# Half of the large weight slabs loaded from float32 in two stages, and stored as bfloat16 in the second of them

## What was changed

`late` is every second of the 37 slabs (the odd numbers, 18 of them). Their second use, which lies in the fourth stage (k = 2), counts as a new one: GpSimd loads it from float32 with conversion again. `keeps` takes the place of `is_new` for the stores: a late slab is stored as bfloat16 at its second use and not at its first. The other slabs, and all uses from the fifth stage on, are as before.

```diff
     seen_slab = {}
     for n, slab in enumerate(wuse):
         seen_slab.setdefault(slab, n)
+    late = [slab for slab in range(SLAB_O, NSLAB) if slab not in HOMES and slab % 2]
     is_new = [seen_slab[slab] == n and slab not in HOMES for n, slab in enumerate(wuse)]
+    keeps = [new and slab not in late for slab, new in zip(wuse, is_new)]
+    for slab in late:
+        seen_slab[slab] = wuse.index(slab, seen_slab[slab] + 1)
+        is_new[seen_slab[slab]] = keeps[seen_slab[slab]] = True
...
-        if is_new[n]:
+        if keeps[n]:
             before.setdefault(first_keep[n] if n in first_keep else w_first[n], []).append(("wkeep", n))
...
                 if n >= NSLOT:
                     is_full(pool, key)
-                    if is_new[n - NSLOT]:
-                        pool.wait_ge(kept[slot], 16 * sum(is_new[q] for q in range(slot, n, NSLOT)))
+                    if keeps[n - NSLOT]:
+                        pool.wait_ge(kept[slot], 16 * sum(keeps[q] for q in range(slot, n, NSLOT)))
                 pool.dma_start(out=wsl[slot][:, :], in_=w_d[wuse[n], :, :]).then_inc(l_wn[slot], 16)
...
-                        sp.wait_ge(kept[first_n % NSLOT], 16 * sum(is_new[q] for q in range(first_n % NSLOT, first_n + 1, NSLOT)))
-                    if n >= NSLOT and is_new[n - NSLOT]:
-                        sp.wait_ge(kept[slot], 16 * sum(is_new[q] for q in range(slot, n, NSLOT)))
+                        sp.wait_ge(kept[first_n % NSLOT], 16 * sum(keeps[q] for q in range(first_n % NSLOT, first_n + 1, NSLOT)))
+                    if n >= NSLOT and keeps[n - NSLOT]:
+                        sp.wait_ge(kept[slot], 16 * sum(keeps[q] for q in range(slot, n, NSLOT)))
                     sp.dma_start(out=wsl[slot][:, :], in_=wb_d[wuse[n], :, :]).then_inc(l_w[slot], 16)
```

## The computation

```python
h = rmsnorm(x, g_mix); p = h @ w_in                          # slabs 0-8
q_sb, k_sb, v_sb, c_q, c_kv, k_rope = split(p)
o_sb  = stick_breaking_attention(q_sb, k_sb, v_sb)           # 8 heads of 64
q  = rmsnorm(c_q, g_cq) @ w_uq;  kv = rmsnorm(c_kv, g_ckv) @ w_ukv   # slabs 13-15
o_mla = mla_attention(q_nope, rope(q_rope), k_nope, rope(k_rope), v)
x = x + concat([rmsnorm(o_sb), rmsnorm(o_mla)]) @ w_out      # slabs 9-12
u = causal_depthwise_conv(rmsnorm(x, g_ffn) @ w_up)          # slabs 16-37
x = x + (silu(gate) * val) @ w_down                          # slabs 38-48
out = rmsnorm(x, g_final)
```

## Baseline

| | |
|---|---|
| time, median of 3 (lowest to highest) | 2467.51 us (2463.31 to 2665.71) |
| profiled execution: time, span of its slowest core | 2470.14 us, 2468.6 us |
| cores, shortest to longest | 2456.8 to 2468.6 us |
| busy: TensorE, ScalarE, VectorE, GpSimd | 90%, 76%, 60%, 30% |
| chain that ended last: TensorE, VectorE, ScalarE, issue, DMA | 56%, 14%, 11%, 9%, 6% |
| granted TensorE clock, mean of the slowest core | 0.966 |
| DMA, mean over the span | 161 GB/s |

### One profiled run, no edit

How to read it: one execution, slowest core, us unless ns; L and a number is a source line. 1 busy time by engine, 2 the same in 40 slices (tenths; PEclk the granted TensorE clock), 3 DMA queues, 4 the chain that set the end, 5 groups by cost and what they waited for, 6 DMA issues and landing times.

```text
span 2468.6 us, 37393 instructions; the slowest of 8 cores (2456.8 to 2468.6 us)
## 1 busy us (share of the span) xinstructions
PE 2219.5 (90%) x10728; PEld 1005.9 (41%) x10728; DVE 1483.8 (60%) x2386; ACT 1872.9 (76%) x3648; POOL 738.3 (30%) x570
## 2 busy tenths in 40 slices
PE   6768798899999999999989899899999889999897
PEld 2333343444444444444434444444444434344243
DVE  5535466465765666655676556656675569544664
ACT  2555697578888999987585479857888879999473
POOL 3202155221441213332154214522142304220252
PEclk9888899999999999999999999999999989999899
DMA  9757899955445554345745664464543433432342
GB/s 185 219 181 189 208 210 214 266 190 173 146 146 166 165 176 140 122 140 173 239 134 162 187 225 137 142 197 152 171 141 112 146 126 106 124 102 74 117 145 86
DMA packets 178222, 397.06 MB, mean 161 GB/s; under 512 B 20960, under 2 KB 105440, under 8 KB 178016
## 3 DMA queue, kind: packets, MB, share of 16 engines
q1 hardware_dynamic: 170960, 368.97, 47.6%
q0 software_dynamic: 7056, 25.69, 6.6%
HBM read 345.29 MB, written 78.64 MB: 172 GB/s over the span
## 4 chain that ended last, share of the span: by engine, by line
PE 56%; DVE 14%; ACT 11%; issue 9%; DMA 6%; SPq 3%; POOL 1%; DVEq 0%; ACTq 0%; POOLq 0%
PE pb L58 56%; DVE yb L70 6%; ACT eb L61 3%; ACT yb L61 3%; ACT a_sb L61 2%; DMA ob<-w_all 2%; DVE lks L64 1%; DVE ob L70 1%; DMA q_s<-stg 1%; DVE x L70 1%; DMA q_n<-stg 1%; DVE hb L70 1%; DVE yb L67 1%; ACT ml_sb L61 1%; ACT sp_sb L61 1%
## 5 line engine op out<-in xcount | busy, mean ns | idle before, releaser
L58 PE MATMUL pb<-hb,wsl 128*128 128x512 bf16 x3712 | 910.1, 383 | 67.3 <-DVE yb L70 33.1
L61 ACT ACTIVATE a_sb<-pb 128x512 bf16<-128x512 f32 (+2 forms) x1152 | 636.5, 587 | 173.1 <-PE pb L58 161.2
L70 DVE SCALAR_TENSOR_TENSOR yb<-pb,cf_sb,yb 128x511 f32<-128x511 f32 x704 | 525.8, 748 | 216.9 <-ACT yb L61 193.2
L64 DVE TENSOR_TENSOR lks<-lks,sp_sb 128x512 bf16<-128x512 bf16 (+2 forms) x576 | 323.2, 566 | 472.1 <-PE pb L58 460.7
L58 PEld LDWEIGHTS pb<-hb,wsl 128*128 128x128 bf16 x3712 | 355.0, 98 | 498.0 <-DVE yb L70 62.2
L58 PE MATMUL pb<-a_sb,vq 128*128 128x512 bf16 (+3 forms) x1280 | 429.5, 351 | 9.4 <-DVE ob L73 5.9
L64 POOL TENSOR_TENSOR yb<-yb 128x512 f32<-128x512 f32 x176 | 235.8, 1340 | 568.2 <-DVE yb L64 472.9
L58 PE MATMUL pb<-gt,wsl 128*128 128x512 bf16 x1408 | 355.1, 383 | 42.5 <-POOL gt L64 18.9
L61 ACT ACTIVATE e_sb<-pb 128x512 f32<-128x512 f32 (+2 forms) x576 | 336.0, 583 | 62.3 <-PE pb L58 61.4
L61 ACT ACTIVATE sp_sb<-e_sb 128x512 bf16<-128x512 f32 (+2 forms) x576 | 356.1, 618 | 28.1 <-DVE lks L64 27.3
L64 POOL TENSOR_TENSOR gt<-yb,sg 128x512 bf16<-128x512 f32 x176 | 204.5, 1162 | 296.2 <-ACT sg L61 291.8
(11 more groups left out here) (77 smaller groups left out, 2120.3 us busy)
## 6 DMA issues: line engine op xcount, KB each, us to landing
wsl<-wb SPq DMA_DIRECT2D x331, 512.0 KB, 3.8
xr<-x SPq DMA_DIRECT2D x72, 512.0 KB, 4.9
wsl<-w_all POOLq DMA_DIRECT2D x44, 512.0 KB, 10.8
wb<-wsl SPq DMA_DIRECT2D x44, 512.0 KB, 11.2
out<-x SPq DMA_DIRECT2D x32, 512.0 KB, 3.8
vq<-v_s SPq DMA_DIRECT2D x80, 192.0 KB, 3.5
vq<-v_m SPq DMA_DIRECT2D x80, 192.0 KB, 3.2
kq<-k_s SPq DMA_DIRECT2D x80, 128.0 KB, 3.2
```

The lines of the kernel that those rows point to most:

```text
L58: return self.at(self.eng.matmul(*args, **kw))
L61: return self.at(self.eng.activation(**kw))
L64: return self.at(self.eng.tensor_tensor(**kw))
L70: return self.at(self.eng.scalar_tensor_tensor(**kw))
```

## Timing with the edit

The edit hardly moved the run time (+0.39%).

The change makes the kernel slightly slower: ratio to the kernel before 1.0039, 95% interval 1.0023 to 1.0056, which is 9.6 us of 2467.5. The profiled execution took 2478.54 us, its span is 2477.0 us (before: 2470.14 and 2468.6). The plain medians of the eight executions of each, 2521.27 and 2504.65 us, hold executions in which one half of the chip ran at a lower clock; the ratio leaves those out.

A forecast was written before the change was run, and what follows sets the result against it. The prediction took TensorE to set the end. It counted 15 us saved in the third stage and 5 us paid in the fourth, 10 us net: 2457 us, range 2436 to 2476, within 2% at 0.96.

The forecast's parts named there:

- the end is set by TensorE: Whole kernel: TensorE sets the end, with matmuls 56% of the chain of waits.
- TensorE's 30 us of idle time in the third stage: Third stage, 250 to 500 us: TensorE idles 35.0 us, about 30 us of it the price of the crowded stage.
- 12 to 18 us come back: Third stage: taking out 18 stores, about 30 us of transfer time, returns 12 to 18 us of the 30.
- the fourth stage has room for about 60 us more of transfer time: Fourth stage: about 60 us of added transfer time brings the DMA share near 0.7, no saturation.
- GpSimd's order and the query store cost 3 to 8 us: Fourth stage: later gate products on GpSimd and a query store in heavier traffic cost 3 to 8 us together.
- The delayed query store: Fourth stage: the query store, 3.16 us on the chain, meets heavier traffic; part of the 3 to 8 us.
- the gate products of the feed-forward part: Fourth stage, GpSimd: a block's gate product stands behind a wait for a later matmul group; part of 3 to 8 us.
- The strongest way to the other side: Loads hold up GpSimd and sync queue; fourth stage idles 20 us more, third returns 5: 2483 us; no chance given.

## Review

### Why the prediction was wrong

The main cause of the measured outcome: the 18 converting loads that GpSimd issues in the fourth stage cost about 15 us, some 10 to 20 by the intervals (with the stores moved and these loads kept as bfloat16 loads of the sync engine, the kernel took 0.9977 of the time before; with the loads added it took 1.0039), while moving the stores gives back only 5.7 us. The added loads by themselves, with all stores where they had been, made it 1.0053. The forecast was 2457 us, 10 us faster; it became 9.6 us slower.

- **That the end is set by TensorE, and that the change acts in the third and the fourth stage.** Right. Nearly all of the difference between the two traces lay in five stretches of TensorE's work, between 273 and 726 us; its matmuls come in the same order in both, so they can be compared one by one, here as the median of six cores.
- **That TensorE's 30 us of idle time in the third stage are the price of the full DMA queues, and that of the 30 us of transfer time taken out with the stores 12 to 18 us come back.** This step failed. The transfers did thin out: in 350 to 400 us the DMA share fell from 1.01 to 0.87. But TensorE's busy time there went from 46.16 to 46.43 us of 50, and the wait for a float32 slab at 465 us, 4.5 to 7.3 us before, was still 4.5 to 7.4 us. With the 18 stores left out and nothing else done, the kernel gained 4 us (ratio 0.9983, interval 0.9964 to 1.0001); with them moved, 5.7 us. Most of it is one wait: ScalarE needed a staging tile near 280 us, and the store of projected queries from it landed sooner, which took 40 matmuls from 25.9 to 20.1 us. TensorE's idle time in a stretch of high DMA share had been put down to that share; only the part behind a transfer that the removed ones had delayed could come back. Before the change, on the slowest core, TensorE waited in that stage 15.2 us for staging tiles, 6.3 us for a float32 slab, 6.3 us for GpSimd's gate products and some 10 us for other engines' results.
- **That the fourth stage has room for about 60 us more of transfer time.** Right as to size: the mean share over 500 to 820 us rose from 0.52 to 0.67 on the slowest cores, it was 0.80 in 650 to 700 us, and TensorE was busy there for 49.48 us of 50. The 18 stores in that stage cost nothing visible.
- **That GpSimd's order and the query store cost 3 to 8 us.** This term was too small, 13 to 15 us were measured, and half of its mechanism was another than the one named. The delayed query store was rightly named: 40 matmuls at 585 us went from 9.6 to 15.8 us. In GpSimd's order it was the gate products of the feed-forward part that were to be late, and they cost nothing: the 620 matmuls beside them, 592 to 722 us, took 129.8 us before and after. What came late were squares (for the norm of the attention output), and they acted by way of VectorE, which the prediction left out. GpSimd's issue of the load of slab 11 had to wait for a matmul group, which held four squares back by 6.5 us; they then ran without a gap, and a VectorE addition of 0.41 us stood still for 7.92 us beside them, so that TensorE idled 3.92 us where it had idled 1.16. At 722 us one more issue, of 0.59 us and without a wait, shifted three squares so that an addition took 2.81 us instead of 0.42 and TensorE lost 1.5 us.

  The two long stalls were also followed by matmuls at the lower clock level, 0.4 us apart instead of 0.2: 2.8 us more of idle time made the first stretch 4.2 to 5.4 us longer, by core, and 3.8 us more made the second 6.2 us longer on core 0. With the load issued behind the squares the first stretch went back from 15.3 to 10.0 us (kernel at 1.0013 of before), with four of the 18 slabs (17, 19, 21 and 23) treated as in the kernel before the second went from 15.8 to 9.7 us (kernel at 1.0005), with both the kernel was at 0.9997. The first repair costs something itself: 260 matmuls behind it took 60.1 us, and 59.4 with both repairs, against 58.3 in the change, as TensorE waits behind a key store.
- **The strongest way to the other side.** It said that the third stage would return only 5 us and the fourth idle 20 us more, by GpSimd and the sync queue held up: 2483 us. That is nearly what happened, 5.7 us and 13 to 15 us, save that the fourth stage was not as crowded as the third (a share of 0.67 against 0.90 before), and that the sync queue's waits on the new stores took no part: with all 18 loads added and no store in the fourth stage, all three losses were there.

Open: the slowest core lost more than the median core (8.4 us between the profiled spans, against 5.2 us for the last matmul in the median of six cores). In these two executions the slowest core of the change had lost 4.7 us ahead of everything that differs, and had got 3.3 us of a gain that lay between 2.6 and 8.1 us on the six cores compared. All kernels tried have the same program up to there, and these first 600 matmuls took between 162.3 and 171.2 us in them, so the 4.7 us lie within that scatter; no run tells more. Nor do the effects of the two repairs add up: 0.0026 and 0.0034 alone, 0.0042 together, with intervals of about 0.0015 to either side or more.

### What to carry to other kernels

Moving traffic out of a stretch with a full DMA share is worth only the waits in it that end with a transfer; add those up by name, and take off the ones that wait for something that stays. A DMA issue on a computing engine usually costs more by its wait than by its 0.6 us, though in one place here the 0.6 us alone cost TensorE 1.5: before adding one, look at which instruction stands behind it in that engine's order, and what the other engines need from that. When a load is the suspect, putting it behind the next piece of real work is a short trial; look then for what it delays in its new place, here 1.7 to 4.1 us on four of six cores.

### What the runs showed of the hardware

- A VectorE addition of two bfloat16 operands, 0.41 us by itself, took 7.92 us when it met four GpSimd squares in a row (1.88 to 1.91 us each), and ended 0.28 us after the last of them. Another took 2.81 us beside three squares in a row and ended 0.29 us after the last. Neither got in between two of them. In the kernel before, and in the one with the load moved, the squares took 1.9 to 2.3 us, and VectorE's instructions got through one after another, at 1.92, 1.36 and 4.67 us. The Trainium skill, "SBUF — State Buffer", section "SBUF: two separate sides", says that the two engines share one pair of ports as an exclusive lock: of a VectorE instruction with two inputs in SBUF and a GpSimd instruction that reads SBUF, the one that starts first has it for its whole length, and the other is blocked. The trace agrees that the addition was shut out, here for four instructions on end. By the recorded starts the first to start did not win: the addition begins at 506.15 us, the first square at 506.35. (GpSimd's times are rough in the profile, so which was first stays open; VectorE's 7.92 us is not rough.)
- A converting load of a 128 x 2048 slab took twice the transfer time of a plain one: 35.13 MB in 8.8% of 2477 us are 3.3 us per 0.52 MB landed, 359.53 MB in 45.8% are 1.65 us (the first of these queues also moved some 2.6 MB that are not slabs). In the Trainium skill, "DMA: Bandwidth & Descriptors", section "SWDGE vs HWDGE vs iDMA", conversion in a transfer belongs to the DMAs that GpSimd issues; all 62 of these loads are issued by GpSimd here, and no run tried it elsewhere.
- Three converting loads, issued in the 24 us before it, were enough to let a small query store land in 6.1 to 6.9 us on the six cores instead of 2.4 to 3.6, at a mean DMA share of 0.78 on the slowest core in 550 to 600 us; without them, and with the two slab stores issued there kept, it landed in 2.3 to 3.9 us. The slab stores alone, at a share of 0.66, left TensorE's stretch there at 9.8 us as against 9.6.
